# Expert weights loaded two ring places at a time, in longer runs

### What is the reference?

```python
def expert_block(args):
    blk, e = args
    tok = lax.dynamic_slice(row_token, (blk * EXPERT_BLOCK,), (EXPERT_BLOCK,))
    hu = t_pad[tok] @ w_up[e] + b_up[e]            # (.., 1024) @ (1024, 2048)
    x_glu = jnp.minimum(hu[:, 0::2], SWIGLU_LIMIT)
    x_lin = jnp.clip(hu[:, 1::2], -SWIGLU_LIMIT, SWIGLU_LIMIT)
    act = x_glu * jax.nn.sigmoid(SWIGLU_ALPHA * x_glu) * (x_lin + 1.0)
    return act @ w_down[e] + b_down[e]             # (.., 1024) @ (1024, 1024)
```

### Which lines change?

Places are filled in pairs. An up load is 2 MB and takes two neighbouring rows of `w_up` for a partition, one run of 16 KB where there was one of 8 KB. A down load fills two places too, and its rows of `w_down` are now also neighbours, so that its runs are 8 KB where they were 4 KB. The last expert's last two down places are loaded singly. Semaphores for loading and for use are now one for a pair. Since the rows of a partition are others than before, ScalarE and VectorE write gathered tokens and activations in an order to match, through strided reads. The waits of four first loads move to the even place of the pair, and the load of `x1` waits for the fourth down place of expert 30 where it waited for the third.

```diff
-        w_slot = [sem(f"w_slot{k}") for k in range(SLOTS)]
-        slot_used = [sem(f"slot_used{j}") for j in range(PER)]
-        up_done, down_done = slot_used[KT - 1], slot_used[PER - 1]
+        w_pair = [sem(f"w_pair{k}") for k in range(SLOTS // 2)]
+        w_last = sem("w_last")
+        pair_used = [sem(f"pair_used{j}") for j in range(PER // 2)]
+        up_done, down_done = pair_used[KT // 2 - 1], pair_used[PER // 2 - 1]
...
-        up_v = w_up.rearrange("l e (k p) f -> (l e) p k f", p=P)
-        down_v = w_down.rearrange("l e (q a p) f -> (l e) p q a f", p=P, a=2)
+        up_v = w_up.rearrange("l e (k p a) f -> (l e) p k (a f)", p=P, a=2)
+        down_v = w_down.rearrange("l e (q p a) f -> (l e) p q (a f)", p=P, a=2)
...
-                for j in range(PER):
+                for j in range(0, PER, 2):
                     k, used = slot_of(p, j)
                     if used:
                         held_by, held_as = divmod(PER * p + j - SLOTS, PER)
-                        sp.wait_ge(slot_used[held_as], items_then if held_by == p - 1 else items_before)
-                    elif k == 13:
+                        sp.wait_ge(pair_used[held_as // 2], items_then if held_by == p - 1 else items_before)
+                    elif k == 12:
                         sp.wait_ge(sel_ready, 1)
...
                     if j < KT:
-                        src = up_v[bass.ds(e, 1), :, j, :].rearrange("e p f -> (e p) f")
-                        dst = ring[:, k, :]
+                        src = up_v[bass.ds(e, 1), :, j // 2, :].rearrange("e p f -> (e p) f")
+                        sp.dma_start(pair_at(k), src).then_inc(w_pair[k // 2], 16)
+                    elif p < E - 1 or j < PER - 2:
+                        src = down_v[bass.ds(e, 1), :, j - KT:j - KT + 2, :].rearrange("e p q f -> (e p) q f")
+                        sp.dma_start(ring[:, k:k + 2, :], src).then_inc(w_pair[k // 2], 16)
                     else:
-                        src = down_v[bass.ds(e, 1), :, j - KT, :, :].rearrange("e p a f -> (e p) a f")
-                        dst = ring[:, k, :].rearrange("p (a f) -> p a f", a=2)
-                    sp.dma_start(dst, src).then_inc(w_slot[k], 16)
-            sp.wait_ge(slot_used[KT + 2], items_then)
+                        for q in range(2):
+                            src = down_v[bass.ds(e, 1), :, 2 + q, :].rearrange("e p f -> (e p) f")
+                            sp.dma_start(ring[:, k + q, :], src).then_inc(w_last if q else w_pair[k // 2], 16)
+            sp.wait_ge(down_done, items_then)
...
-                a.activation(xg_tok, bank[7][:, 0:256], ACT.Copy).then_inc(xg_copied, 1)
+                a.activation(xg_tok.rearrange("p (a n) -> p a n", a=2), bank[7][:, 0:256].rearrange("p (n a) -> p a n", a=2),
+                             ACT.Copy).then_inc(xg_copied, 1)
...
-                    pe.wait_ge(w_slot[at], 16 * use + 16)
+                    if k % 2 == 0:
+                        pe.wait_ge(w_pair[at // 2], 16 * use + 16)
...
-                    ins.then_inc(slot_used[k], 1)
+                    if k % 2:
+                        ins.then_inc(pair_used[k // 2], 1)
...
-                v.tensor_scalar(glu, bank[4][:, 0:512:2], LIMIT, None, ALU.min).then_inc(glu_ready, 1)
+                v.tensor_scalar(in_rows(glu), hu_parts[:, 0, :, :], LIMIT, None, ALU.min).then_inc(glu_ready, 1)
```

More of the change, by code:

```diff
@@ L382, in slot_of, with pair_at @@
             return (PER * p + j) % SLOTS, (PER * p + j) // SLOTS
+        def pair_at(k):
+            return ring[:, k:k + 2, :].rearrange("p a f -> p (a f)")
         x1 = ring[:, slot_of(E - 2, KT)[0], :].rearrange("p (h d) -> p h d", h=TH)
@@ L407, in _ @@
             sp.wait_ge(hg_ready, 1)
-            for q in range(4):
-                sp.dma_start(ring[:, 8 + q, :].rearrange("p (a f) -> p a f", a=2),
-                             down_v[0, :, q, :, :]).then_inc(w_slot[8 + q], 16)
+            for k in (8, 10):
+                sp.dma_start(ring[:, k:k + 2, :], down_v[0, :, k - 8:k - 6, :]).then_inc(w_pair[k // 2], 16)
             for n in range(L_LRU, L_END):
                 sp.wait_ge(load_used, used_before(n) + 1)
-                for k in (2 * (n % BAYS), 2 * (n % BAYS) + 1):
-                    sp.dma_start(ring[:, k, :], up_v[0, :, k, :]).then_inc(w_slot[k], 16)
+                k = 2 * (n % BAYS)
+                sp.dma_start(pair_at(k), up_v[0, :, k // 2, :]).then_inc(w_pair[k // 2], 16)
             sp.wait_ge(x1_ready, 2 * TH)
@@ L430, in _ @@
                         sp.wait_ge(x1_kept, 16)
-                    elif k == 19:
                         sp.wait_ge(gateT_ready, 1)
-                    elif k == 21:
+                    elif k == 20:
                         sp.wait_ge(posT_done, 2)
                     if j < KT:
-                        src = up_v[bass.ds(e, 1), :, j, :].rearrange("e p f -> (e p) f")
-                        dst = ring[:, k, :]
-                    else:
-                        src = down_v[bass.ds(e, 1), :, j - KT, :, :].rearrange("e p a f -> (e p) a f")
-                        dst = ring[:, k, :].rearrange("p (a f) -> p a f", a=2)
-                    sp.dma_start(dst, src).then_inc(w_slot[k], 16)
-            sp.wait_ge(slot_used[KT + 2], items_then)
+                        src = up_v[bass.ds(e, 1), :, j // 2, :].rearrange("e p f -> (e p) f")
[3 more added lines that the diff above has]
+                        sp.dma_start(ring[:, k:k + 2, :], src).then_inc(w_pair[k // 2], 16)
+                    else:
+                        for q in range(2):
+                            src = down_v[bass.ds(e, 1), :, 2 + q, :].rearrange("e p f -> (e p) f")
+                            sp.dma_start(ring[:, k + q, :], src).then_inc(w_last if q else w_pair[k // 2], 16)
+            sp.wait_ge(down_done, items_then)
             sp.dma_start(x1, out_v).then_inc(x1_back, 16)
@@ L1105, in down @@
                     at, use = slot_of(p, KT + q)
-                    pe.wait_ge(w_slot[at], 16 * use + 16)
+                    if q % 2 == 0:
+                        pe.wait_ge(w_pair[at // 2], 16 * use + 16)
+                    elif p == E - 1 and q == 3:
+                        pe.wait_ge(w_last, 16)
                     for b in range(2):
@@ L1112, in down @@
                                             tile_position=(0, 32 * r))
-                    ins.then_inc(slot_used[KT + q], 1)
+                    if q % 2:
+                        ins.then_inc(pair_used[(KT + q) // 2], 1)
             def end_of(p):
@@ L1523, in _, with in_rows @@
             link(v.tensor_copy(gate_item[:, :, :].rearrange("p h i -> p (h i)"), bank[3][:, 0:TH * ITEMS]))
+            hu_parts = bank[4].rearrange("p (n a two) -> p two a n", a=2, two=2)
+            def in_rows(of):
+                return of.rearrange("p (a n) -> p a n", a=2)
             def activate(i, first):
@@ L1529, in activate @@
                 v.wait_ge(up_done, i + 1)
-                v.tensor_scalar(glu, bank[4][:, 0:512:2], LIMIT, None, ALU.min).then_inc(glu_ready, 1)
-                v.tensor_scalar(lin, bank[4][:, 1:512:2], LIMIT, -LIMIT, ALU.min, ALU.max).then_inc(lin_ready, 1)
+                v.tensor_scalar(in_rows(glu), hu_parts[:, 0, :, :], LIMIT, None, ALU.min).then_inc(glu_ready, 1)
+                v.tensor_scalar(in_rows(lin), hu_parts[:, 1, :, :], LIMIT, -LIMIT, ALU.min, ALU.max).then_inc(lin_ready, 1)
                 v.wait_ge(xgT_done, i + 2)
```

### Where does the old version spend its time?

One profiled execution on the slowest core, in us unless ns is written; L12 is line 12 of the kernel. 1 busy time (PEld: TensorE's weight loads), 2 busy tenths in 40 slices (PEclk: granted clock), 3 DMA queues, 4 the chain that ended last, 5 costly groups with the idle time before them and its releaser, 6 DMA issues.

```text
span 1301.8 us, 27687 instructions
## 1 busy us (share of the span) xinstructions
PE 1138.7 (87%) x10651; PEld 545.9 (42%) x10651; DVE 368.9 (28%) x887; ACT 257.6 (20%) x552; POOL 45.8 (4%) x114
## 2 busy tenths in 40 slices
PE   4999989999999887788999799997797997979996
PEld 1887767866444231132433224342231331414333
DVE  1467677744311120011211012121011220212123
ACT  1216854202111110111111011111010210101112
POOL 3000001023000000000000000000000000000000
PEclk9999999999998997798999899998797998989998
DMA  9976535563799999999999997999999999999997
GB/s 371 333 267 243 197 135 190 177 258 146 326 399 417 415 418 417 418 417 417 418 412 417 416 417 297 370 417 417 417 416 416 417 417 417 417 417 417 406 417 293
DMA packets 96340, 468.98 MB, mean 360 GB/s; under 512 B 8526, under 2 KB 9784, under 8 KB 60392
## 3 DMA queue, kind: packets, MB, share of 16 engines
q1 hardware_dynamic: 93584, 465.60, 88.6%
q10 hardware_dynamic: 2312, 1.72, 0.5%
q0 software_dynamic: 368, 0.57, 0.2%
HBM read 465.76 MB, written 2.10 MB: 359 GB/s over the span
## 4 chain that ended last, share of the span: by engine, by line
PE 49%; SPq 27%; DMA 13%; DVE 5%; issue 3%; ACT 3%; DVEq 0%; ACTq 0%
SPq L441 26%; PE gate_ps L1096 14%; DMA store<-in_w_up_dram 12%; PE y_ps L821 9%; PE bank L1109 8%; PE y_ps L909 4%; PE y_ps L1060 3%; PE y_ps L941 2%; PE bank L958 1%; PE gate_ps L1079 1%; DMA store<-in_w_in_dram 1%; PE bank L966 1%; PE gate_ps L1087 1%; DVE store L1249 1%; ACT L698 1%
## 5 line engine op out<-in xcount | busy, mean ns | idle before, releaser
L1096 PE MATMUL gate_ps<-store,mod_add 128*32 128x512 f32 x3392 | 430.5, 638 | 68.9 <-DMA store<-in_w_up_dram 68.9
L1096 PEld LDWEIGHTS gate_ps<-store,mod_add 128*32 128x32 f32 x3392 | 97.7, 112 | 317.2 <-issue 163.6
L1109 PE MATMUL bank<-store,mod_add 128*32 128x256 f32 x3392 | 200.6, 387 | 12.0 <-DMA store<-in_w_down_dram 11.9
L1530 DVE TENSOR_SCALAR mod_add<-gate_ps 128x256 f32<-128x256 f32 x53 | 22.5, 424 | 548.3 <-PE gate_ps L1096 548.3
L821 PE MATMUL y_ps<-store 128*128 128x256 f32 x656 | 148.8, 384 | 2.6 <-PE y_ps L821 1.5
L1109 PEld LDWEIGHTS bank<-store,mod_add 128*32 128x32 f32 x3392 | 104.9, 111 | 100.4 <-issue 22.4
L821 PEld LDWEIGHTS y_ps<-store 128*128 128x128 f32 x656 | 124.0, 192 | 24.0 <-issue 5.4
L698 ACT ACT_TABLE_LOAD x32 | 41.1, 1283 | 377.8 <-PE bank L966 377.8
L703 ACT ACTIVATE bd<-bank 128x256 f32<-128x256 f32 x53 | 20.3, 383 | 251.5 <-PE bank L1109 251.5
L1079 PE MATMUL gate_ps<-ident,mod_add 128*128 128x128 f32 x170 | 38.9, 313 | 34.6 <-DVE mod_add L1539 34.6
L1060 PE MATMUL y_ps<-bd,mod_add 32*128 32x256 f32 x864 | 64.3, 410 | 3.6 <-PE y_ps L1048 0.3
(11 more groups left out here) (328 smaller groups left out, 890.3 us busy)
## 6 DMA issues: line engine op xcount, KB each, us to landing
store<-in_w_up_dram SPq DMA_DIRECT2D x256, 1024.0 KB, 20.8
store<-in_w_down_dram SPq DMA_DIRECT2D x128, 1024.0 KB, 24.1
store<-in_w_ada_dram SPq DMA_DIRECT2D x12, 2048.0 KB, 12.7
store<-in_w_in_dram SPq DMA_DIRECT2D x10, 2048.0 KB, 9.5
store<-in_w_br_attn_dram SPq DMA_DIRECT2D x2, 2048.0 KB, 7.7
store<-in_w_br_lru_dram SPq DMA_DIRECT2D x2, 2048.0 KB, 8.1
store<-in_w_mix_out_dram SPq DMA_DIRECT2D x2, 2048.0 KB, 8.3
store<-in_x_dram SPq DMA_DIRECT2D x1, 1024.0 KB, 5.4
```

Source lines behind the costliest of these rows:

```text
L1096: ins = pe.matmul(hu[32 * c:32 * c + 32, :], xgT[:, k % 2, k // 2, :], ring[:, at, 512 * c:512 * c + 512], start=False, stop=(k == KT - 1) ...
L1109: ins = pe.matmul(dn[32 * r:32 * r + 32, 0:256], actT[:, P * b + 32 * q:P * b + 32 * q + 32], ring[:, at, D * b + 256 * r:D * b + 256 * r ...
L1530: v.tensor_scalar(glu, bank[4][:, 0:512:2], LIMIT, None, ALU.min).then_inc(glu_ready, 1)
```

### How fast was the old version?

| what | value |
|---|---|
| time, median of 3 runs | 1309.19 us (1309.12 to 1310.25) |
| profiled execution, its own time | 1303.62 us |
| span of the profiled execution | 1301.8 us |
| TensorE matmul busy | 1138.7 us (87%) |
| VectorE / ScalarE busy | 368.9 / 257.6 us |
| DMA, whole span | 468.98 MB, 360 GB/s mean |
| up loads | 256 of 1 MB, 20.8 us from issue to landing (median) |
| down loads | 128 of 1 MB, 24.1 us from issue to landing (median) |

### Faster or slower?

The kernel now needs 0.77% less time.

| kernel | median, us | ratio to the kernel before, 95% interval |
|---|---|---|
| before, beside the change | 1309.12 | |
| changed | 1298.36 | 0.9923 (0.9908 to 0.9938) |
| before, beside the experiments | 1307.82 | |
| changed, second set of runs | 1295.09 | 0.9910 (0.9895 to 0.9924) |

The change takes 10 to 12 us off.

A forecast was written before the change was run, and what follows sets the result against it. The prediction took the DMA to bound the kernel where the change acts: 6 to 12 us saved by longer runs, less about 2.7 for the coarser grain, left 3 to 9 us less; it chose 1302 us, range 1295 to 1310.

The forecast's parts named there:

- What bounds the stage: Where the change acts, the DMA sets the pace: engines at 1.01 to 1.02, TensorE waiting 68 us for up weights.
- A cost for each run: In the weight stream, each run costs time, so down in 4 KB runs goes at 409 GB/s, up in 8 KB at 420 to 421.
- the next halving helps up by half as much: For up loads, halving the number of runs helps half as much as for down: 427 GB/s, an expert in 29.6 us.
- How much of it counts: Savings count only where the DMA sets the pace, 400 to 726 and 818 to 1103 us: 20 experts, 6 to 12 us less.
- down's term: Down loads at 421 GB/s bring an expert from 30.2 to 29.9 us; over 20 counted experts, 6 us less.
- down alone helps: Low case: only down loads speed up, to 421 GB/s, so 0.3 us an expert come off, 6 us in all.
- both help: High case: down at 421 and up at 427 GB/s, so 0.6 us an expert come off, 12 us in all.
- The coarser grain: At changes of pace (752, 818, 1159 us) a pair is ready or free one place, 0.89 us, later: about 2.7 us lost.
- stretches that don't count: Outside 400 to 726 and 818 to 1103 us TensorE is nearly full, so a faster stream saves nothing there.
- The strongest way to the other side: One place of delay returns in each of 20 starved experts: 18 us lost against 6 to 12 gained, ending near 1318 us.
- Taken as nothing: The strided reads and the moved first waits were each taken to cost nothing.

### Why was the prediction right?

The forecast was that the kernel would end some microseconds earlier, 1302 us with 1295 to 1310 as its range. It took 1298.4 us, against 1309.1 before. **The main cause is the length of the contiguous runs that each partition reads from HBM: with only the down runs doubled to 8 KB, each load still 1 MB into one place of the ring, the kernel took 1299.8 us against 1307.8 us before (ratio 0.9934), while loads of 2 MB into two places (pairs) with the old runs took 1309.4 us (ratio 1.0012).** Step by step:

- *What bounds the stage.* That the DMA bounds it held. Its engines stay at a share of 1.00 to 1.02 in nearly all the expert stage, and the time followed the rate: 417 GB/s before, 421 with 8 KB runs throughout (1299.8 us with single places, 1302.4 with pairs), 425 with 16 KB for up (1295.1 us in the same set of runs).
- *A cost for each run.* The reading of 409 GB/s as down in 4 KB runs and 421 as up in 8 KB runs held: in the kernel before, 808 of the 852 large packets of the stretch at 409 are smaller than 8 KB, and with 8 KB runs for down the low stretches rose to 421. So did the guess that the next halving helps up by half as much, to 427 GB/s: a stretch of the changed kernel that holds 16 KB packets alone was at 426, and the full slices of the page, up and down together, at 423 to 428. The packet records say the same in every kernel, with loads of 1 MB or 2 MB: the median packet takes 161 ns at 4 KB, 312 to 313 ns at 8 KB and 613 ns at 16 KB, so one long packet takes some 9 ns less than two of 4 KB, and some 12 ns less than two of 8 KB. Two steps remove 16,384 packets each from the queue (90,528 to 74,144 to 57,760 with pairs). The 402.7 MB of expert weights take 965.6 us at 417 GB/s, 956.4 at 421 and 946.3 at 425.5. That is 9 to 10 us for 1,024 packets on each of 16 engines: 9 to 10 ns a packet. The Trainium skill, "DMA: Bandwidth & Descriptors", section "Measured (HBM→SBUF, 128 partitions, SWDGE, issued from GpSimd)", puts the floor of a 4 KB load issued from GpSimd down to its 64 packets, at about 10.5 ns each. The 9 to 12 ns here, at 4 to 16 KB and from another queue, are close to that; no run here shows whether it is the same cost.
- *How much of it counts.* The prediction let 611 us, 20 experts, count, and so 6 to 12 us: 6 for down's runs and 6 for up's. Up's step measured 6.0 us (0.46%, between the kernels with pairs). Down's measured 7.3 us with pairs, give or take 2, and 8.6 us (6.4 to 11.0) with single places. So down's term was too small. What an expert saves was right (9.2 us over 32 experts are 0.3 us each); too small, as far as these runs show, was the number of experts that count. The forecast's own terms, 6 and 6 less 2.7, give 1300 us; 1302 was chosen as a centre between "down alone helps" and "both help", which was too careful. Of the some 4 us by which 1302 was too high, about half is this choice and the rest down's term.
- *Where the rest of the gain stayed.* The rates alone would save 965.6 - 946.3 = 19.3 us. The DMA rests longer when the ring is full. Set against each kernel's own full rate, the slices of the page from the 12th to the 38th lack some 16 us before, and some 26 and 24 us in the two traces of the changed kernel. So 8 to 10 us go back as rest, and 9 to 11 are left, close to the 10 to 12 measured. That closeness is partly luck: the slices lack some 20 us with down's runs alone doubled, and 23 with pairs, with the old runs and with 8 KB runs alike, and for these three kernels the same sum comes out some 3.5 to 5.5 us slower than measured. All of it is set against one trace of the kernel before, an execution 5.5 us faster than that kernel's median. So that part of the gain goes back as rest is shown, its size only roughly. The coarser grain has a part in it as well as the faster stream, for the kernel with pairs and the old runs lacks 23 us at the old rate. The prediction had this in the form of stretches that don't count.
- *The coarser grain* (places waited for and freed by twos). Priced at 2.7 us, it cost 1.6 us (0.4 to 2.7) with the old runs and 2.9 us with 8 KB runs, where the spread of the runs leaves near 0 to 6. So the size agrees, within a wide margin. How it was built up is less sure: TensorE's work on a place was taken as 0.89 us, but behind a wait the clock may be at 0.50, and two places then took 3.64 us. The strongest way to the other side, a delay that comes back in each of 20 experts for 18 us, did not happen: with the old runs pairs cost 2.7 us at most.
- *Taken as nothing.* The strided reads held: VectorE's clamp took 424 ns before and 425 after, ScalarE's copy 383 ns in both. The moved first waits show nothing either. The first load of the second expert starts 1.1 us later in the changed kernel's trace (332.4 to 333.5 us), but it starts at 333.6 us too in the kernel with down's runs alone doubled, whose waits were not moved.

The profiled executions differ by 3.9 us alone, where the medians differ by 10.8. Most of this is the execution of the kernel before, 1303.6 us against its median of 1309.1; the changed kernel's was 1.2 us over its own. In the changed kernel's the clock was at 0.50 behind the last starved load and in the last down pass, and in a second trace of it these pieces were at full clock and the span was 4.7 us shorter. But the last down pass was slow in the trace before too (5.32 us against 5.89 and 3.63).

### What carries over to other kernels?

Where the DMA engines are at a share of 1.0, cut the stream into stretches by what is loaded and compare their rates: a difference by run length is a gain that can be had by giving each partition neighbouring rows, at the price of a matching order of the other operand. Check first, by the packets in each stretch, that a stretch holds one kind of load. Not all of the gain in the stream comes out: of the 19.3 us that the rates promised here, 10 to 12 did, for a faster stream and a coarser grain both let the DMA rest longer. Going from 1 to 2 MB a load brought nothing by itself; if longer runs can be had without it, as for down here, the grain need not become coarser. That one step gave some 8 us, and pairs with 16 KB runs for up some 3 us more.

### What did the runs show of the hardware?

- Runs of 4, 8 and 16 KB still differ: 409, 421 and 426 GB/s from HBM into 128 partitions, in stretches that hold nearly one size alone, and 161, 313 and 613 ns for the median packet. With a cost of 9.5 ns taken off for each of the 2,048 packets an engine moves in the changed kernel's expert stage, 946.3 us become 926.8, an estimated 434 GB/s without any packet cost; with 12 ns it is 437.
- The Trainium skill, "DMA: Bandwidth & Descriptors", section "Where 436 GB/s comes from", gives 16 ports of 32 bytes at 850 MHz, 435.2 GB/s, as the ceiling. The estimates of 434 and 437 GB/s lie on both sides of it.
- Eight matmuls behind one and the same wait took 3.64 us in one execution and 1.92 us in another, at a granted clock of 0.50 and 1.00. These matmuls and the last down pass (5.89 and 3.63 us) make up 4.0 of the 5.7 us by which two traces of one kernel differ behind this wait.
- Profiled executions stray from their kernel's median: 5.5 us under it in the kernel before, 1.2 over in the changed kernel, 4.0 over with pairs and the old runs.
